# Alternating the two heads of a pair in the prompt attention of a hybrid decoder step

## The chip, the core and the metric

The kernel is one launch on one core of a Trainium2 chip. The metric is the time of one execution on the device in microseconds. TensorE multiplies matrices and transposes into PSUM, VectorE and ScalarE work on rows from SBUF or PSUM, GpSimd on SBUF alone, and SyncE issues transfers. Each engine runs its own instructions in the order in which they are written and waits on semaphores.

## What is computed

The reference is one layer of a decoder: a prompt of 1024 rows and 8 sequences of 8 sampled rows each go through a normalisation, one input projection, two groups of heads (attention and retention), an output projection, an MLP and a final normalisation. What matters here is the attention of the prompt, 8 heads of 64 columns, causal, with three dilated windows:

```python
ATT_BRANCHES = ((128, 1), (512, 4), (2048, 16))
for window, dil in ATT_BRANCHES:
    o, lse = _dilated_branch_prompt(qa, ka, va, window, dil)
    outs.append(o); lses.append(lse)
att = _combine(outs, lses).reshape(B, S, ATT_WIDTH)   # weighted by softmax(lses)
```

Since the branches are combined by their softmax denominators, the kernel does one softmax for each row with a bias that is the logarithm of the number of branches that see a key.

## The kernel before

The kernel is a row of stages: modulation, projection, prompt attention, prompt retention, the sampled rows, output projection, MLP, last normalisation. Only `stage_prompt_attention` matters here.

It takes the heads in pairs: a loop of two rounds (`i`) with two pairs each (`s`), four passes in all. Both heads of a pair lie in one tile of 128 columns. A pass has 16 units (`UNITS`); a unit is one head `h` and one tile `q` of 128 queries. It needs the keys 0 to (q+1)*128, so its width is q+1 tiles of 128, from 1 to 8. `unit(u)` (L672) gives head and query tile of the u-th unit, and all engines call it: it sets the order. Before, units 0 to 7 are the first head with widths 1 to 8, units 8 to 15 the second head with widths 8 down to 1.

A unit goes through these steps:

- scores (TensorE, L734): for each 512 keys three passes (high by high, high by low, low by high part) into PSUM banks 0-1 or 2-3, in turn. It waits until the unit two before has been read from there (`scored`, L728).
- score (VectorE, L838): adds the bias, writes `prob` (three buffers in turn) and takes the maximum; L842 negates it. It waits for `made` of its unit.
- exponent (ScalarE, L791): exponential with the sum of the row.
- normalise (VectorE): reciprocal (L847) and multiply of `prob` by it (L849).
- turn (TensorE, L740): one transpose for each tile of `prob`, into banks 4-5. It waits for the multiply (`prob_done`).
- copy (ScalarE, L813): banks 4-5 to `probT`, two buffers in turn.
- values (TensorE, L746): one matmul for each tile, into banks 6-7, rows 0-63 for the first head and 64-127 for the second.

The order on each engine is written out by hand. TensorE begins a pass with scores of units 0, 1 and 2 and the turn of unit 0. Then its step `u` is: scores of unit u+3, wait for `probT` of unit u, turn of unit u+1, values of unit u. VectorE alternates the score of unit u+1 with the normalisation of unit u; ScalarE the exponent of unit u+1 with the copy of unit u.

In the first pass of a round the last steps have no scores left; in place of those, steps 13 and 14 transpose the queries and the keys of the next pair (`turn_heads`, L755, 8 transposes each). ScalarE then takes the queries after the copy of unit 14 (L797) and the keys after the copy of unit 15 (L801), VectorE the low parts of both after its last multiply (L856, L860, which writes `att_klo`), and the next pass's scores wait for these (L761). In the second pass of a round there is none of this: the next round begins with `turn_heads` when its loop comes round. At a pass's end ScalarE and VectorE write the high and low part of the result (L819, L872) from banks 6-7.

GpSimd does the rotary embedding of each pair's queries and keys (L710 to L713) as soon as its data have been loaded (SyncE, L693); the loads of the third and fourth pair wait until TensorE has ended the pass two before.

Of the kernel before, what the change touches and what calls it, by code (L numbers as in the profile page):

```python
# [30 lines left out]
TT = S // P  # L31
# [610 lines left out]
def stage_prompt_attention(nc, io, ps, ident, mix_hi, mix_lo):  # L642
# [6 lines left out]
    with st.ctx:  # L649
# [21 lines left out]

        def unit(u):  # L672

            h, q = divmod(u, TT)
            return h, (TT - 1 - q if h else q)

        proj = io["proj"][0:S, :].rearrange("(t p) c -> p t c", p=P)
# [39 lines left out]
        def _(pe):  # L717
# [3 lines left out]
            with pe.Fori(0, 2) as i:  # L721
                for s in range(2):
                    base = i * 2 * UNITS + s * UNITS

                    def scores(u):
                        h, q = unit(u)
                        if u >= 2:
                            pe.wait_ge(scored, base + u - 1)  # L728
                        width = (q + 1) * P
                        for c in range(0, width, CH):  # L730
                            e = min(width, c + CH)
                            out = banks(ps, 2 * (u % 2), 2)[:, c:e]
                            for a, (x, y) in enumerate(((q_hi, k_hi), (q_hi, k_lo), (q_lo, k_hi))):
                                mm = pe.matmul(out, x[h][:, q * P:(q + 1) * P], y[:, c:e], start=(a == 0), stop=(a == 2))  # L734
                        mm.then_inc(made, 1)

                    def turn(u):
                        pe.wait_ge(prob_done, base + u + 1)
                        for k in range(unit(u)[1] + 1):
                            mm = pe.transpose(banks(ps, 4, 2)[:, k * P:(k + 1) * P], prob[u % 3][:, k * P:(k + 1) * P], ident[:])  # L740
                        mm.then_inc(prob_turned, 1)

                    def values(u):
                        h, q = unit(u)
                        for k in range(q + 1):
                            mm = pe.matmul(banks(ps, 6, 2)[HD * h:HD * (h + 1), q * P:(q + 1) * P],  # L746
                                           v[s][:, k, HD * h:HD * (h + 1)], probT[u % 2][:, k * P:(k + 1) * P],
                                           start=(k == 0), stop=(k == q))
                        mm.then_inc(pv_done, 1)
# [1436 lines left out]
```

## Time and profile before

| what | before |
|---|---|
| three runs, median | 2006.0 us (2001.94 to 2022.94) |
| span of the profiled execution | 2013.2 us |
| TensorE matmul busy | 1742.1 us, 87% |
| VectorE busy | 759.6 us, 38% |
| ScalarE busy | 465.9 us, 23% |
| GpSimd busy | 469.1 us, 23% |
| prompt attention, from the first scores to the last value product | 441.6 to 637.9 us |

The span runs from the first to the last instruction of one execution that was profiled; the runs are others. "idle before" in a row is the time that the engine stood still just ahead of that instruction, and the arrow names what ended it. Matmuls are pipelined: their shown length reaches into the next one, so a step's length is better read from start to start. PEclk is TensorE's granted clock; 1.00 is 2.4 GHz and 0.50 is 1.2 GHz.

### The profile page before, as it was taken

How to read it: one execution, taken by the hardware profiler on the slowest of the kernel's cores; microseconds unless marked ns; L12 is line 12 of the kernel's file. 1: busy time of each engine (PE TensorE's matmuls, PEld its weight loads, DVE VectorE, ACT ScalarE, POOL GpSimd, SP SyncE). 2: the span in 40 equal slices, each digit the busy share in tenths (PEclk: the TensorE clock that was granted, in tenths of full speed). 3: DMA queues.
4: the chain of work that ended last, by engine and by line, in shares of the span. 5: the costliest groups of instructions: out<-in, count | busy, mean ns of one | idle time of the engine just before them, and what ended most of it. 6: DMA issues, size and time to landing. Idle time of an engine off the chain costs nothing. (4 is left out here: it accounts for less than half of the span.)

```text
span 2013.2 us, 22061 instructions
## 1 busy us (share of the span) xinstructions
PE 1742.1 (87%) x8144; PEld 1337.4 (66%) x8144; DVE 759.6 (38%) x1384; ACT 465.9 (23%) x710; POOL 469.1 (23%) x218
## 2 busy tenths in 40 slices
PE   6599999959896754888889679999999999999990
PEld 1488888847775643444348558888888888888880
DVE  4921122036554744221112343333333333333368
ACT  0422222225553210211112231211111111111111
POOL 0233333220001510000003252222222222222243
PEclk9799999979998655999989889999999999999995
DMA  7544343341102217777451311111111111111114
GB/s 260 189 161 144 139 168 121 116 136 48 58 0 71 80 33 198 205 209 191 123 176 43 111 53 42 42 42 42 42 42 42 52 51 51 50 46 42 42 31 142
DMA packets 135863, 192.86 MB, mean 96 GB/s; under 512 B 9339, under 2 KB 84139, under 8 KB 135604
## 3 DMA queue, kind: packets, MB, share of 16 engines
q1 hardware_dynamic: 123542, 169.16, 27.0%
q10 hardware_dynamic: 12272, 23.07, 3.1%
q8 instruction: 28, 0.46, 0.1%
q14 instruction: 21, 0.17, 0.0%
HBM read 163.20 MB, written 29.00 MB: 95 GB/s over the span
## 5 line engine op out<-in xcount | busy, mean ns | idle before, releaser
L1960 DVE TENSOR_TENSOR res<-res,ps 128x512 f32<-128x512 f32 x256 | 175.7, 688 | 156.2 <-PE ps L2028 155.8
L1800 POOL TENSOR_TENSOR mlp_w_lo<-mlp_w_raw,mlp_w_hi 128x2048 fp32r<-128x2048 f32 x32 | 147.5, 4612 | 336.0 <-ACT mlp_w_hi L1796 333.1
L1993 PE MATMUL ps<-mix_hi,mlp_w_hi 128*128 128x512 f32 x512 | 205.1, 401 | 6.8 <-POOL mlp_w_lo L1800 4.8
L2028 PE MATMUL ps<-mlp_w_hi,mlp_h_hi 128*128 128x512 f32 x512 | 201.1, 393 | 6.2 <-PE ps L1999 5.4
L1993 PE MATMUL ps<-mix_lo,mlp_w_hi 128*128 128x512 f32 x512 | 202.4, 395 | 0.0
L1993 PE MATMUL ps<-mix_hi,mlp_w_lo 128*128 128x512 f32 x512 | 201.8, 394 | 0.0
L2028 PE MATMUL ps<-mlp_w_hi,mlp_h_lo 128*128 128x512 f32 x512 | 199.4, 389 | 0.0
L2028 PE MATMUL ps<-mlp_w_lo,mlp_h_hi 128*128 128x512 f32 x512 | 199.3, 389 | 0.0
L1936 DVE TENSOR_TENSOR mlp_h_lo<-mlp_pos,mlp_h_hi 128x512 fp32r<-128x512 f32 x64 | 65.1, 1018 | 326.6 <-ACT mlp_h_hi L1882 324.4
L557 POOL TENSOR_TENSOR inp_a_lo<-inp_room,inp_a_hi 128x2048 fp32r<-128x2048 f32 x24 | 110.6, 4609 | 216.2 <-ACT inp_a_hi L600 216.2
L579 PE MATMUL ps<-inp_whi,z_hi 128*128 128x512 f32 x384 | 151.5, 395 | 10.6 <-DVE inp_wlo L529 7.8
L579 PE MATMUL ps<-inp_wlo,z_hi 128*128 128x512 f32 x384 | 150.6, 392 | 0.0
L579 PE MATMUL ps<-inp_whi,z_lo 128*128 128x512 f32 x384 | 150.4, 392 | 0.0
L1993 PEld LDWEIGHTS ps<-mix_hi,mlp_w_hi 128*128 128x128 f32 x512 | 97.5, 190 | 29.4 <-POOL mlp_w_lo L1800 5.1
L1856 POOL TENSOR_TENSOR mlp_pos<-mlp_pos 128x512 f32<-128x512 f32 x64 | 66.7, 1042 | 209.6 <-ACT mlp_pos L1888 209.6
L2028 PEld LDWEIGHTS ps<-mlp_w_hi,mlp_h_hi 128*128 128x128 f32 x512 | 96.1, 188 | 29.1 <-issue 8.8
L1993 PEld LDWEIGHTS ps<-mix_hi,mlp_w_lo 128*128 128x128 f32 x512 | 97.5, 190 | 22.5
L1993 PEld LDWEIGHTS ps<-mix_lo,mlp_w_hi 128*128 128x128 f32 x512 | 97.6, 191 | 20.3
L2028 PEld LDWEIGHTS ps<-mlp_w_hi,mlp_h_lo 128*128 128x128 f32 x512 | 96.1, 188 | 20.2
L2028 PEld LDWEIGHTS ps<-mlp_w_lo,mlp_h_hi 128*128 128x128 f32 x512 | 96.1, 188 | 19.5
L1888 ACT ACTIVATE mlp_pos<-ps 128x512 f32<-128x512 f32 x64 | 38.3, 599 | 284.9 <-PE ps L1993 284.9
L537 DVE TENSOR_TENSOR x_s<-ps,x_s 9x256 f32<-9x256 f32 x24 | 9.9, 412 | 242.3 <-ACT x_s L617 242.3
(337 smaller groups left out, 2938.4 us busy)
## 6 DMA issues: line engine op xcount, KB each, us to landing
mlp_w_raw<-in_w_ff SPq DMA_DIRECT2D x32, 1024.0 KB
inp_room<-in_w_ada SPq DMA_DIRECT2D x16, 1024.0 KB
proj<-inp_row ACTq DMA_DIRECT2D x54, 256.0 KB, 2.4
K<-in_cache_k SPq DMA_DIRECT2D x48, 256.0 KB, 6.4
cache_V<-in_cache_v SPq DMA_DIRECT2D x48, 256.0 KB
mod_w<-in_w_ada SPq DMA_DIRECT2D x4, 2048.0 KB, 15.6
inp_room<-in_w_ada_f SPq DMA_DIRECT2D x8, 1024.0 KB
x<-in_w_in ACTq DMA_DIRECT2D x16, 512.0 KB, 6.6
```

The lines of the kernel that those rows point to most:

```text
L537: dve.tensor_tensor(a_row[j % 2], ps[0:NC, 6 + j % 2, 0:AW_CH], a_row[j % 2], ALU.add).then_inc(added, 1)
L557: pool.tensor_tensor(a_lo[:], a_raw[s], a_hi[:].bitcast(F32), ALU.subtract).then_inc(a_ready, 1)
L579: mm = pe.matmul(bank, z[:, k, cols], w[s][:, k, :], start=(k == 0 and a == 0), stop=(k == KT - 1 and a == len(parts) - 1))
L1800: pool.tensor_tensor(lo, raw[:], hi.bitcast(F32), ALU.subtract).then_inc(ready, 1)
L1856: pool.tensor_tensor(x, x, x, ALU.mult).then_inc(sq_done, 1)
L1888: act.activation(pos[u % 2][:], ps[:, u, :], ACT.Relu).then_inc(relu_done, 1)
L1936: dve.tensor_tensor(h_lo[s][:, j, cols], pos[u % 2][:], h_hi[s][:, j, cols].bitcast(F32), ALU.subtract).then_inc(h_ready, 1)
L1960: dve.tensor_tensor(dst, dst, ps[:, 5 + o % 3, :], ALU.add).then_inc(added, 1)
L1993: mm = pe.matmul(ps[:, u, :], w[:, k, j * P:(j + 1) * P], z[:, k, rows], start=(k == 0 and a == 0), stop=(k == KT - 1 and a == 2))
L2028: mm = pe.matmul(out, h, w, start=(a == 0), stop=(a == len(parts) - 1))
```

## The change

`unit(u)` counts differently. The number of a unit is no longer head by head: even units are the first head with widths 1 to 8, odd units the second head with widths 8 down to 1. The widths of a pass are now 1, 8, 2, 7, 3, 6, 4, 5, 5, 4, 6, 3, 7, 2, 8, 1, where they were 1 to 8 and 8 to 1. Nothing else is changed: the steps, the buffers and the semaphores are as they were.

```diff
         def unit(u):
 
-            h, q = divmod(u, TT)
+            q, h = divmod(u, 2)
             return h, (TT - 1 - q if h else q)
```

TensorE, opening of the first pass, before; `att_khi`, `att_klo`, `att_qhi` and `att_qlo` are the high and low parts of keys and queries, the last figure is the number of keys, and x2 means two such rows. Three rows of the same width make one unit's scores (of 512 keys at most).

```order
L734 MATMUL ps<-att_khi,att_qhi 128x256
L734 MATMUL ps<-att_klo,att_qhi 128x256
L734 MATMUL ps<-att_khi,att_qlo 128x256
L728 ISA
L734 MATMUL ps<-att_khi,att_qhi 128x384
L734 MATMUL ps<-att_klo,att_qhi 128x384
L734 MATMUL ps<-att_khi,att_qlo 128x384
L740 MATMUL ps<-ident,att_prob 128x128
```

The same place after, from the second half of the scores of unit 1 on:

```order
L734 MATMUL ps<-att_khi,att_qhi 128x512
L734 MATMUL ps<-att_klo,att_qhi 128x512
L734 MATMUL ps<-att_khi,att_qlo 128x512
L728 ISA
L734 MATMUL ps<-att_khi,att_qhi 128x256
L734 MATMUL ps<-att_klo,att_qhi 128x256
L734 MATMUL ps<-att_khi,att_qlo 128x256
L740 MATMUL ps<-ident,att_prob 128x128
```

Between the scores of unit 0 and the first transpose stood a 2-wide and a 3-wide unit; now an 8-wide one (six passes of 512, of which the last three are shown) and a 2-wide one.

VectorE, opening of a pass, in the difference of the two: the score of unit 1 (L838) and the multiplies (L849) of units 0 and 1.

```order
 L837 MEMSET att_waited 128x1
+L838 ISA att_prob,att_top<-ps,att_bias 128x1024
+L838 ISA att_top 128x1
+L842 TENSOR_SCALAR att_neg<-att_top 128x1
+L847 RECIPROCAL att_inv<-att_total 128x1
+L849 TENSOR_SCALAR att_prob<-att_prob,att_inv 128x128
+L835 REGISTER_ALU
+L837 MEMSET att_waited 128x1
 L838 ISA att_prob,att_top<-ps,att_bias 128x256
 L838 ISA att_top 128x1
 L842 TENSOR_SCALAR att_neg<-att_top 128x1
```

The multiply of unit 0 (128x128) stands behind a score of 1024 keys; before, it stood behind one of 256.

TensorE, end of the first pass of a round, before; `att_qk` are the next pair's queries and keys. The values of unit 14 and 15 stand in one row.

```order
L746 MATMUL ps<-att_probT,att_v 64x128 x4
L771 REGISTER_ALU
L753 ISA
L755 MATMUL ps<-ident,att_qk 128x128 x8
L740 MATMUL ps<-ident,att_prob 128x128 x2
L746 MATMUL ps<-att_probT,att_v 64x128 x3
L771 REGISTER_ALU
L755 MATMUL ps<-ident,att_qk 128x128 x8
L740 MATMUL ps<-ident,att_prob 128x128
L746 MATMUL ps<-att_probT,att_v 64x128 x3
```

The same place after:

```order
L746 MATMUL ps<-att_probT,att_v 64x128 x7
L771 REGISTER_ALU
L753 ISA
L755 MATMUL ps<-ident,att_qk 128x128 x8
L740 MATMUL ps<-ident,att_prob 128x128 x8
L746 MATMUL ps<-att_probT,att_v 64x128 x2
L771 REGISTER_ALU
L755 MATMUL ps<-ident,att_qk 128x128 x8
L740 MATMUL ps<-ident,att_prob 128x128
L746 MATMUL ps<-att_probT,att_v 64x128 x9
```

The turn of unit 14 has 8 transposes in place of 2, and the last row 8 + 1 value products in place of 2 + 1.

## Rows read from the trace of the kernel before

**Rows 1.** The page's first line.

```profile
span 2013.2 us, 22061 instructions
```

**Rows 2.** Windows: second pass, and its middle; span, busy by engine, PEclk, DMA share, GB/s.

```profile
490.33:534.75 44.42, 43.94 (x288) 35.68 (x288) 25.99 (x97) 23.30 (x48) 4.39 (x6) 0.96 0.20 59
494.00:534.00 40.00, 39.99 (x273) 32.75 (x272) 22.68 (x81) 21.59 (x43) 4.39 (x6) 0.99 0.12 35
```

**Rows 3.** Waits of the stage: who waited for whom, us in total, times, longest.

```profile
ACT att_probT L813 <- PE ps L740: 77.5, 62, 2.1
```

**Rows 4.** Timeline of TensorE, first pass: start us, us, instruction.

```profile
459.70 0.93 PE L740 MATMUL ps<-ident,att_prob 128*128 128x128 f32 x7
...
468.11 1.96 PE L746 MATMUL ps<-att_probT,att_v 128*64 128x128 f32 x16
470.00 0.50 PE L734 MATMUL ps<-att_khi,att_qhi 128*128 128x512 f32 x1
...
477.07 0.44 PE L734 MATMUL ps<-att_khi,att_qhi 128*128 128x384 f32 x1
...
477.71 0.71 PE L740 MATMUL ps<-ident,att_prob 128*128 128x128 f32 x5
...
479.80 0.39 PE L734 MATMUL ps<-att_khi,att_qhi 128*128 128x256 f32 x1
...
480.26 0.60 PE L740 MATMUL ps<-ident,att_prob 128*128 128x128 f32 x4
```

**Rows 5.** Timeline of TensorE: end of the first pass, start of the second.

```profile
485.12 0.87 PE L746 MATMUL ps<-att_probT,att_v 128*64 128x128 f32 x6
485.92 1.09 PE L755 MATMUL ps<-ident,att_qk 128*128 128x128 f32 x8
...
487.90 0.43 PE L746 MATMUL ps<-att_probT,att_v 128*64 128x128 f32 x2 [0.20 <-ACT att_probT L813]
490.33 0.33 PE L734 MATMUL ps<-att_khi,att_qhi 128*128 128x128 f32 x1 [2.00 <-DVE att_klo L860]
```

**Rows 6.** Timeline of VectorE: 8-wide scores, the multiplies that follow, a 1-wide multiply.

```profile
456.43 1.22 DVE L838 CUSTOM_DVE_ANT_0 att_prob<-ps,att_bias 128x1024 f32<-128x1024 f32 x1 [1.13 <-issue]
...
457.95 0.69 DVE L849 TENSOR_SCALAR att_prob<-att_prob,att_inv 128x896 f32<-128x896 f32 x1
459.91 1.22 DVE L838 CUSTOM_DVE_ANT_0 att_prob<-ps,att_bias 128x1024 f32<-128x1024 f32 x1 [1.27 <-issue]
...
594.00 0.29 DVE L849 TENSOR_SCALAR att_prob<-att_prob,att_inv 128x128 f32<-128x128 f32 x1
```

**Rows 7.** Timeline of TensorE: two waits in the openings of second and fourth pass.

```profile
491.68 0.69 PE L734 MATMUL ps<-att_khi,att_qhi 128*128 128x384 f32 x1 [0.40 <-DVE att_top L838]
...
594.35 0.48 PE L740 MATMUL ps<-ident,att_prob 128*128 128x128 f32 x1 [0.49 <-DVE att_prob L849]
```

**Rows 8.** Windows at the openings of first, second and fourth pass (columns as rows 2).

```profile
441.63:447.00 5.37, 5.23 (x17) 3.63 (x17) 3.54 (x21) 2.36 (x8) 2.78 (x4) 0.50 0.43 129
491.50:495.20 3.70, 3.52 (x11) 2.29 (x11) 2.83 (x17) 2.13 (x8) 0.00 (x0) 0.54 1.03 309
...
593.30:600.10 6.80, 6.30 (x21) 4.27 (x21) 4.15 (x20) 3.24 (x11) 0.00 (x0) 0.55 0.00 0
```

**Rows 9.** Timeline of ScalarE: an 8-wide exponential, an 8-wide copy, a 2-wide copy.

```profile
457.88 1.15 ACT L791 ACTIVATE att_prob<-att_prob,att_neg 128x1024 f32<-128x1024 f32 x1
...
464.41 1.01 ACT L813 COPY att_probT<-ps 128x1024 f32<-128x1024 f32 x1 [1.70 <-PE ps L740]
...
485.22 0.37 ACT L813 COPY att_probT<-ps 128x256 f32<-128x256 f32 x1 [1.39 <-PE ps L740]
```

**Rows 10.** Timelines of VectorE and GpSimd: 4-wide multiplies, and GpSimd's rotary products.

```profile
478.77 0.49 DVE L849 TENSOR_SCALAR att_prob<-att_prob,att_inv 128x512 f32<-128x512 f32 x1
...
495.56 2.90 POOL L710 TENSOR_TENSOR att_tmp<-att_qk,att_rope 128x256 f32<-128x256 f32 x4 [46.89 <-DMA att_v<-proj]
...
497.81 0.93 DVE L849 TENSOR_SCALAR att_prob<-att_prob,att_inv 128x512 f32<-128x512 f32 x1
```

## The prediction

> **What bounds the kernel now.** I read the page first, then the windows of the attention stage, its waits, and the timelines of its engines. The profiled execution has a span of 2013.2 us [rows 1]; the three runs shown have a median of 2006.0, 7.2 us less, and lie between 2001.94 and 2022.94. I make the sum as a difference on the span and put it on the median. The change touches only the prompt attention, which runs from about 441.6 to 637.9 us, a tenth of the span, in four passes, one for each head pair. In the middle of a pass TensorE is the bound, fully so: 39.99 us busy in a stretch of 40.00 [rows 2]. ScalarE's copies wait for TensorE's transposes 62 times, 77.5 us in all [rows 3]; the others are ahead of TensorE there, or wait for it. So an order of units can gain or lose only where TensorE waits: at a pass's opening, at its end and at the boundary between two passes. All four passes have the same 16 units before and after, with the same widths, so TensorE's instructions are the same in number and shape. Below, "n-wide" is a unit of n tiles of 128 keys, and S, T and V are its scores, its transposes and its value product.
>
> **Lengths from the rows.** From start to start at the full clock, V of an 8-wide unit takes 470.00 - 468.11 = 1.89 us, S of a 3-wide 0.64, S of a 2-wide 0.46 [rows 4]; V of a 3-wide takes 485.92 - 485.12 = 0.80 [rows 5]. The line through the two V's is 0.15 + 0.218 per tile: 0.37 for one tile, 0.58 for two. VectorE starts a score pass 0.21 us after TensorE has gone on to its next instruction (459.91 against 459.70), and comes 1.52 us after the start of an 8-wide pass (456.43 to 457.95) to the multiply of the unit before [rows 4, 6].
>
> **The opening.** Before, the widths are 1, 2, 3, 4: every chain is short, and TensorE waits there four times in the four passes: 0.40 in the second, 0.51 in the third, 0.40 and 0.49 in the last, 1.8 us together (two of the four stand in [rows 7]). Now they are 1, 8, 2, 7.
> Step 1: T of unit 0 needs its multiply, and VectorE's program has the 8-wide score of unit 1 ahead of that. After S of unit 1 this takes 0.21 + 1.52 + 0.35 = 2.08 us, the last from the start of a 1-wide multiply to TensorE's transpose (594.00 to 594.35) [rows 6, 7]. TensorE has only S of unit 2 to do in it: 0.46 at the full clock, 0.92 at half. The openings run at a granted clock of 0.50 to 0.55, the lower level, 1.2 GHz, for nearly all of it [rows 8], so the wait is 2.08 - 0.92 = 1.16 (1.62 at the full clock).
> Step 2: T of unit 1 needs ScalarE's 8-wide exponential, which starts 1.45 us after the score (456.43 to 457.88) and takes 1.15 and some 0.1 for its sum [rows 6, 9], and an 8-wide multiply (an estimate of 0.76, from 0.29 for one tile [rows 6] and 0.49 for four [rows 10]). TensorE meanwhile has S of the 7-wide unit 3. At half clock that covers it, at full clock 0.4 us is left. I take 0.2.
> Step 3: V of unit 1 needs the 8-wide copy of probT, 1.01 us [rows 9], with about 0.16 of starting and signalling; V of unit 0 and S of the 3-wide unit 4 give 0.37 + 0.64 = 1.01 of cover, so 0.17 is waited.
> That is 1.5 us for each pass, 6.1 for four, less the 1.8 that goes: 4.3. Most of it lies in stretches at half clock. If such a stretch keeps its length, work that moves behind it runs twice as fast, so a wait in it costs half of itself. I give back half: 4.3 - 2.15 = 2.1.
>
> **The clock.** At half clock stand 5.4, 3.7, 6.7 and 6.8 us at the four openings [rows 8] (the third, 542.8 to 549.5, is like the last). The short one is that of a pass whose opening had one wait of 0.40 us; the last had two. With 1.5 us of waits in all of them I expect 6.8 in each: 1.4 + 3.1 = 4.5 us more at half clock, 2.2 us of time.
>
> **The end of a pass.** The widths are now 7, 2, 8, 1 where they were 4, 3, 2, 1. T of the 2-wide unit 13 comes behind an 8-wide score again; TensorE has the 7-wide T and only a 1-wide S ahead of it, and I make that 0.2 us late, 0.8 over four passes. V of unit 14 needs an 8-wide copy (1.17 with its starting): in the first and third pass the next pair's 8 transposes (0.93) fill the time beside V of unit 13, in the second and fourth only that V, 0.58, does: 0.59 waited, 1.2 in two passes.
>
> **The boundary.** After the first and third pass ScalarE goes from the copy of unit 14 to the next pair's queries, the copy of unit 15 and the keys, then VectorE splits the keys, and TensorE's next S waits for it, 2.00 us [rows 5]. That chain starts with a copy of 1.01 in place of 0.37 [rows 9], so it is 0.64 longer. TensorE's work beside it grows: V of 2, 8 tiles (0.58 + 1.89) for V of 3, 2 (0.80 + 0.58), 1.09 more. The wait shrinks by 0.45, twice: -0.9. Between the second and third pass everything hangs on the last V alone, in both orders.
>
> **The middle** I cost at nothing. From unit 4 on two neighbours hold 9 or 10 tiles, so TensorE's step is about 2.6 us each time, while VectorE's share of a step is at most some 2 and ScalarE's 1.6. What covers each copy is V of the unit before and an S: at unit 3 it is 0.58 + 0.81 against 1.07, so 0.3 to spare, at the next wide units more. Without that cover, each wide unit would pay what unit 14 does.
>
> **GpSimd.** Its rotary work for the next pair lies in the opening of the second pass too (495.56) and slows a multiply there: 0.93 us against 0.49 for four tiles [rows 10], 0.44 more. In the new order an 8-wide multiply comes by then. If the surcharge is fixed, it is 0.44 again and mostly hidden in step 2; if in proportion, 0.75 becomes 1.42. I take the fixed one, hidden in two passes, and leave 0.9 for the upper bound. The Trainium skill, "SBUF — State Buffer", section "SBUF: two separate sides", has the port pair that VectorE and GpSimd share as an exclusive lock held for a whole instruction, so that the later one blocks and does not merely slow. By that rule the surcharge is at most the rest of one GpSimd instruction, 2.90 / 4 = 0.72 us here, whatever the width; by proportion the sum would be some 0.5 us higher. The row of 0.44 lies within the rule, but no row here has an 8-wide multiply beside GpSimd.
>
> **The sum.** 2.1 + 2.2 + 0.8 + 1.2 - 0.9 = 5.4 us longer: 2018.6 on the span, 2011 on the median. From below: the waits of step 1 alone (4 x 1.16 less 1.8, half given back: 1.4), the ends 1.2, the boundary -0.9, and the two long stretches as short as the short one, -3.1: -1.4. From above: full-clock waits of 2.2 in each opening, GpSimd 0.9, less 1.8, nothing given back: 7.9; the ends 2.0, the boundary 0, and 3.1 us more at half clock in each pass beyond that of before, 6.2: 16.
>
> **The rivals.** *The middle stalls too* (slower): the narrow unit ahead of a wide one doesn't cover the wide one's copy or its multiply. It begins once ScalarE is 0.3 us later than I make it at unit 3. Priced with unit 14's 0.59 at the 8 wide units of each of four passes it is 19 us beside the 5.4: 2030. Against it, ScalarE and VectorE have a third of each step free. *The openings stay at half clock for longer than any now*: a wait of over 1 us is longer than those of the trace. Up to the upper bound: 2016 to 2022. *Nothing, or a small gain*: the 8-wide S keeps TensorE at work where 2- and 3-wide ones left gaps, the half-clock stretch ends sooner, and the boundary is shorter: 2003 to 2007. It decides when the last two stretches are some 3 us shorter each. For it speaks that before, TensorE was idle at just these places; against it, that the new first wait is more than twice the old. A gain of 20 us isn't in reach: the four passes hold no such idle time.
>
> **Chances.** My forecast (2 to 10 us longer) 0.58, nothing or a small gain 0.18, longer at half clock 0.14, the middle stalls 0.08, others 0.02. The range takes in the bounds, -1.4 and 16, and a little for the runs' own scatter on the low side: 2003 to 2022. 1% is 20 us, about what a measurement of this kernel can tell from no change. Only the stalling middle passes it: slower 0.08, faster 0.02, within 0.90.
>
> **What would show it.** Right: in each opening one wait of TensorE of 1.1 to 1.7 us before the first transpose, put down to VectorE's multiply (L849); waits before L746 put down to L813 of some 0.2 at unit 1 and 0.6 at the end of the second and fourth pass; no idle time in the middle; the wait for the split keys at the two inner boundaries about 1.5 us. Wrong: waits at L740 or L746 in the middle, half clock in the middle of a pass, or waits of VectorE on ScalarE that add up.

## The result and the profile after

The changed kernel takes 2023.8 us (median of 20 runs, 2016.1 to 2031.3), the kernel before 2014.3 over as many runs (2001.9 to 2022.9). The ratio is 1.0045, with a 95% interval from 1.0028 to 1.0062: 9 us longer, within 1%, and above the forecast range, which ended at 2022. The direction was as forecast, and so was the kind of loss in the attention stage; where the number was put, and how large it was, were not.

The page of the changed kernel, first line and TensorE's (share of the span, instructions); before, the span was 2013.2 us [rows 1] and TensorE 1742.1 us busy:

```profile
span 2023.3 us, 22061 instructions
PE 1747.0 (86%) x8144; PEld 1343.1 (66%) x8144; DVE 755.9 (37%) x1384; ACT 463.5 (23%) x710; POOL 469.7 (23%) x218
```

Windows of the changed kernel's attention stage and of the middle of its second pass (columns as in rows 2). The same window of before is in the second fence.

```profile
441.19:642.20 201.01, 183.89 (x1200) 151.38 (x1200) 111.92 (x396) 103.41 (x205) 13.19 (x18) 0.94 0.12 35
505.00:534.00 29.00, 28.98 (x203) 23.95 (x201) 17.22 (x68) 16.00 (x33) 0.00 (x0) 1.00 0.05 15
```

```profile
441.64:637.50 195.86, 184.20 (x1199) 149.91 (x1200) 113.56 (x396) 105.71 (x205) 12.96 (x18) 0.94 0.12 36
```

The stage is 5.15 us longer, at the same work and the same granted clock of 0.94. The middle is as full as before: 28.98 of 29.00 us, at the full clock. So the difference is waits of TensorE. Its timeline shows them, here from the first pass's opening to the third's (to be held against rows 5 and 7):

```profile
446.67 0.48 PE L740 MATMUL ps<-ident,att_prob 128*128 128x128 f32 x1 [1.27 <-DVE att_prob L849]
492.21 0.33 PE L734 MATMUL ps<-att_khi,att_qhi 128*128 128x128 f32 x1 [2.00 <-DVE att_klo L860]
496.11 0.33 PE L740 MATMUL ps<-ident,att_prob 128*128 128x128 f32 x1 [1.55 <-DVE att_prob L849]
498.07 1.86 PE L740 MATMUL ps<-ident,att_prob 128*128 128x128 f32 x8 [0.41 <-DVE att_prob L849]
536.35 0.32 PE L740 MATMUL ps<-ident,att_prob 128*128 128x128 f32 x1 [0.60 <-ACT att_probT L813]
545.90 0.44 PE L734 MATMUL ps<-att_khi,att_qhi 128*128 128x128 f32 x1 [4.50 <-DVE att_klo L860]
551.35 0.33 PE L740 MATMUL ps<-ident,att_prob 128*128 128x128 f32 x1 [1.52 <-DVE att_prob L849]
553.30 1.06 PE L740 MATMUL ps<-ident,att_prob 128*128 128x128 f32 x8 [0.39 <-DVE att_prob L849]
```

Each opening has its wait of 1.27 to 1.55 us before the first transpose; the second and third pass have 0.4 more before the turn of the 8-wide unit; the last 8-wide copy costs 0.60 in the second pass (0.60 again in the fourth); it stands before L740 and not before L746, as the wait for that copy comes ahead of the next turn. All of TensorE's waits inside the stage come to 16.97 us, those of before to 11.52: 5.4 more, which is the stage's 5.15 within the reading of modelled ends.

The other half of this execution's 10.1 us lies behind, in the retention stage, whose code is untouched. From its first transpose to its last, after and before:

```profile
662.90:753.20 90.30, 71.14 (x311) 56.82 (x312) 53.36 (x154) 16.72 (x17) 32.93 (x16) 0.59 0.10 30
```

```profile
658.10:743.30 85.20, 66.05 (x312) 52.64 (x312) 55.38 (x154) 16.83 (x17) 32.34 (x16) 0.64 0.11 33
```

The same 311 or 312 matmuls, at a lower mean clock: 0.59 against 0.64. Whether this belongs to the change was the first question of the experiments.

### The profile page after: what moved, and what is told of

It is laid out like the page before. It is cut to its first block and busy times, and to the rows that moved or that the text cites. A ratio compares the mean times of both kernels' runs of the same rounds, so it can differ in the third digit from the quotient of the medians.

```text
span 2023.3 us, 22061 instructions
## 1 busy us (share of the span) xinstructions
PE 1747.0 (86%) x8144; PEld 1343.1 (66%) x8144; DVE 755.9 (37%) x1384; ACT 463.5 (23%) x710; POOL 469.7 (23%) x218
```

## The experiments

Ratios are to the kernel before, with 95% intervals. Every run lists its span and mean granted clock; 2 x (1 - clock) x span is its time at half clock (1.2 GHz). From run to run of one kernel a microsecond more at half clock goes with 0.34 us more span, so two kernels can also be compared at equal half clock, where runs of one kernel scatter by 1 to 2 us instead of 3 to 6. That figure is named with each experiment as "at equal half clock". It is a fit, good to about 1 us for a kernel with 12 runs, and it takes for granted that such a microsecond costs as much in every kernel.

### The changed kernel again

The program is the same.

> The changed kernel once more. In its first profile the attention stage was about 5 us longer than before (five pieces of waiting at the openings and ends) and the retention stage behind it, from its first transpose to its last, 90.1 us in place of 84.8, since TensorE stood longer at half clock there. Theory A: both belong to the change (the retention stage starts some 5 us later and meets the clock differently each time): this profile shows again an attention stage 4 to 6 us longer and a retention stage of 89 to 91 us, span about 2023. Theory B: only the attention part belongs to it, the retention stage differs from execution to execution: here it may be 83 to 87 us and the span 2017 to 2020.

Ratio 1.0045 [1.0020, 1.0069]. The profiled execution has the attention stage of 200.77 us again and a retention stage of 77.9 us, 12 us shorter than in the first profile of the same program:

```profile
441.73:642.50 200.77, 183.60 (x1199) 151.14 (x1200) 111.90 (x396) 103.30 (x205) 13.11 (x18) 0.94 0.12 35
```

```profile
664.10:742.00 77.90, 51.96 (x311) 42.76 (x312) 56.51 (x154) 16.73 (x17) 33.01 (x16) 0.78 0.11 34
```

The span is 2013.2 us, as long as that of the kernel before in its profile. So theory B holds for the retention stage, which is even shorter than the 83 us that theory B allowed: its 78 to 90 us are a matter of the execution (clock 0.78 or 0.59), while the attention stage is 5 us longer both times.

### VectorE normalises unit 0 first

```diff
                     score(0)
+                    normalise(0)
                     for u in range(UNITS):
                         if u + 1 < UNITS:
                             score(u + 1)
-                        normalise(u)
+                        if u:
+                            normalise(u)
```

> The changed order, with one thing more: VectorE normalises unit 0 before it takes the 8-wide score of unit 1. Theory 1 (the opening wait of 1.3 to 1.55 us is the multiply of unit 0 queued behind that score): the wait before the first transpose falls below 0.3 us in each of the four passes, the wait of 0.4 before the turn of unit 1 stays or grows to 0.6, and the time falls by 3 to 5 us against the changed kernel, to a ratio of 1.002 to 1.003 against before. Rival (the wait is the 8-wide scores themselves and the half clock, or it only moves to the next transpose): no shorter opening, ratio 1.0045 again.

Ratio 1.0041 [1.0022, 1.0060]; at equal half clock 8.4 us longer than before, where the changed order alone is 6.8. TensorE's opening of the second pass:

```profile
492.75 0.33 PE L740 MATMUL ps<-ident,att_prob 128*128 128x128 f32 x1 [0.27 <-DVE att_prob L849]
493.93 0.50 PE L734 MATMUL ps<-att_khi,att_qhi 128*128 128x512 f32 x1 [0.86 <-DVE att_top L838]
497.01 1.94 PE L740 MATMUL ps<-ident,att_prob 128*128 128x128 f32 x8 [1.58 <-DVE att_prob L849]
```

The rival holds. The wait before the first transpose shrinks from 1.55 to 0.27 as meant, but the time moves on: 0.86 before the scores of unit 3, which need the bank of the 8-wide unit 1 (VectorE's score of it now starts later), and 1.58 before its turn, 2.7 us where there were 1.96. Some 0.5 of the 1.58 is GpSimd's work beside that multiply, since the third and fourth pass wait 1.03 there; but all four openings together wait 8.1 us too, where the changed kernel's wait 6.4. The queue on VectorE was where the wait showed, not why it was there. What is left as a reason, argued from these rows and not varied by itself, is the chain: an 8-wide unit as second one puts a score, an exponential and a multiply of 1.2, 1.15 and 0.75 us in a row while TensorE has one narrow unit's work.

### Only the opening, and only the end

The opening alone (widths 1, 8, 2, 7, then 3 to 8 and 6 to 1), and the end alone (1 to 6, 8 to 3, then 7, 2, 8, 1). The first:

```diff
-            h, q = divmod(u, TT)
-            return h, (TT - 1 - q if h else q)
+            return [(0, 0), (1, 7), (0, 1), (1, 6), (0, 2), (0, 3), (0, 4), (0, 5),
+                    (0, 6), (0, 7), (1, 5), (1, 4), (1, 3), (1, 2), (1, 1), (1, 0)][u]
```

> Only the opening of each pass is as in the change (widths 1, 8, 2, 7, then 3 to 8 of the first head and 6 to 1 of the second); the ends are those of before. If the openings carry the loss in the attention stage: waits of 1.3 to 1.55 us before the first transpose and 0.4 before the second, stage 4 us longer than before, ratio about 1.002 to 1.004. If the ends carry it: stage at most 1.5 us longer.

Ratio 0.9996 [0.9975, 1.0018]. The waits are those of the changed kernel (`unit` is a line shorter here, so the lines of kernel.py are one lower):

```profile
493.42 0.33 PE L739 MATMUL ps<-ident,att_prob 128*128 128x128 f32 x1 [1.55 <-DVE att_prob L848]
495.38 1.07 PE L739 MATMUL ps<-ident,att_prob 128*128 128x128 f32 x8 [0.40 <-DVE att_prob L848]
```

At equal half clock it is 5.8 us longer than before, of the changed kernel's 6.8: by that measure the opening carries most of the loss. And yet the time is that of before: its runs are 292.5 us at half clock (+-7) where those of before are 309 (+-3). In its profile the attention stage is 197.6 us, 1.7 above that of before in the first profile, with 0.96 of clock:

```profile
439.22:636.80 197.58, 180.48 (x1199) 147.98 (x1200) 112.21 (x396) 104.53 (x205) 12.83 (x18) 0.96 0.12 36
```

Neither expectation foresaw that: the waits are as long, and the time isn't longer. The attention stage stands 14.8 us at half clock in this profile, where it was 22.6 before; why it is less, here and in the rest of the kernel, no run shows.

The second, the end alone, in place of the same two lines:

```diff
+            return [(0, 0), (0, 1), (0, 2), (0, 3), (0, 4), (0, 5), (1, 7), (1, 6),
+                    (1, 5), (1, 4), (1, 3), (1, 2), (0, 6), (1, 1), (0, 7), (1, 0)][u]
```

> Only the end of each pass is as in the change (widths 1 to 6 of the first head, 8 to 3 of the second, then 7, 2, 8, 1). By the prediction's terms: 0.2 us lost at the turn of the 2-wide unit, 0.6 at the last copy in the second and fourth pass, 0.45 gained at the two inner boundaries: stage 1 us longer than before, ratio 1.000 to 1.001. If the ends carry the loss: 3 us or more longer, ratio 1.0015 or above.

Ratio 1.0020 [1.0000, 1.0040]; at equal half clock 1.5 us longer. The ratio is what was expected if the ends carry the loss, but the attention stage isn't 3 us longer: it is 192.9 us in the profile, 3 us shorter than in the first profile of before, with 0.96 of clock. One wait of 0.60 in the second and fourth pass, as in the changed kernel, none before the 2-wide turn, and the boundary unchanged:

```profile
489.46 0.33 PE L733 MATMUL ps<-att_khi,att_qhi 128*128 128x128 f32 x1 [2.00 <-DVE att_klo L859]
...
532.19 0.32 PE L739 MATMUL ps<-ident,att_prob 128*128 128x128 f32 x1 [0.60 <-ACT att_probT L812]
```

So 5.8 + 1.5 is about the 6.8 of the whole: within the fit's 1 us the two parts add up at equal half clock.

### A later start of what lies behind

The order of before; at the end of the stage ScalarE copies a dead buffer (N = 5, 2 or 9 times; `pad` is a semaphore of its own), so that all later stages start later.

```diff
+            act.wait_ge(mix_done, 4)
+            for j in range(N):
+                act.copy(prob[0][:], probT[0][:]).then_inc(pad, 1)
+                act.wait_ge(pad, j + 1)
```

> The order of before, and after the last pass ScalarE makes five copies of 128x1024 (1.02 us each and their signals, about 5.3 us) before the attention stage ends: everything behind starts 5.3 us later and the attention itself is as before. Each run lists its mean granted clock, so the us at half clock can be taken out: over the runs so far a us more at half clock goes with 0.31 us more time, and at equal half clock the change is 6.9 us longer, the rest (1.8 of 8.7) is half clock. Theory S (a later start of the stages behind meets the clock worse): 7 to 10 us longer, with 5 to 12 us more at half clock and a retention stage nearer 90 than 85 us. Rival T (a later start only shifts): 5.3 us longer, half clock within 4 us of that of before.

> As the last with two copies, about 2.1 us. Theory S: the time does not follow the delay, half clock may move either way, by more than 4 us. Rival T: 2.1 us longer (ratio 1.001), half clock within 4 us of before.

> Five copies once more, for the same question. Theory S: half clock 8 us above before again (about 318 us), time 7 us longer. Rival T: half clock 306 to 313 us, time 5 us longer. The retention stage of its profile may be anything from 78 to 90 us by either.

> The order of before with nine copies at the end of the attention stage, about 9.5 us. Five copies gave 4.2 us more at equal half clock and 8 us more at half clock, two copies 1.9 us and 3 us, with an uncertainty of 4 to 5 us on the half clock. Theory S (a later start costs the stages behind half clock): half clock 8 us or more above before again. Rival T (a later start only shifts, and the difference was the spread of executions): half clock within 4 us of before, time 9 us longer.

| copies | us between the two stages, profile | ratio | mean span against before | us at half clock against before |
|---|---|---|---|---|
| 0 | 20.6 | | 2012.4 +-1.1 | 309.0 +-3.0 |
| 2 | 23.1 | 1.0014 [0.9990, 1.0038] | +3.1 +-2.8 | +3 +-9 |
| 5 | 26.6 and 26.9 | 1.0032 [1.0004, 1.0061], 1.0028 [1.0004, 1.0052] | +6.6 +-2.3 | +7.5 +-6.6 |
| 9 | 30.3 | 1.0068 [1.0045, 1.0091] | +12.3 +-3.0 | +17.0 +-8.7 |

By the signs set down for it, theory S came true with nine copies (17 us more at half clock), and two of its three signs came with the first five (7 us longer, 9 us more at half clock); rival T's bound of 4 us on the half clock held for two copies alone. But the retention stage took 78.0 to 87.6 us in the four profiles, no longer than without a delay, and theory S was badly posed: TensorE stands idle in the added time, and most of that is itself at half clock (22.4 us of the 26.6, in the first profile, against 16.4 of 20.6), where TensorE has no work to be slowed. With the added time taken off, 1.5 us (five copies) and 7.5 us (nine) are left, with uncertainties of 7 and 9. The times follow the delays of 2.5, 6.1 and 9.7 us within their uncertainty. A later start by itself shifts; that it also costs clock isn't shown, and can't be excluded below some 3 us.

### Before and after once more

> The kernel before once more, as a yardstick for the others and for a second profile. Ratio within 0.998 to 1.002; attention stage 194 to 197 us; retention stage anywhere from 78 to 90 us if it depends on the execution, 85 if it is a property of the kernel.

Ratio 0.9987 [0.9957, 1.0016]. Attention stage 193.7 us, retention stage 82.8.

> The changed kernel a third time. At equal half clock 6.9 us longer than before again if the waits carry it; half clock near 316 us (6 us above before) if the change brings it there, near 310 if that was chance. Attention stage 200 to 202 us as in both other profiles, since its half clock was 22.6 and 22.9 us there; if it is 197 or below, the length at half clock in the openings is by chance too.

Ratio 1.0045 [1.0023, 1.0068], for the third time. Its profile has a span of 2007.3 us, below that of before in the first profile, with a retention stage of 77.9 us; the attention stage is 200.5 us. The attention stage of the order of before, in the six profiles that have it (before, again, and with the delays), is 192.2 to 196.8, mean 194.5; of the changed order, in three, 200.5 to 201.0. TensorE's waits in it are 10.0 to 11.7 against 17.0. Over all runs the changed kernel is 9.1 us +-1.8 longer in span, 6.8 at equal half clock, and is 6.8 us +-4.9 longer at half clock.

### An order with wide units at the end

In place of the same two lines:

```diff
+            return [(0, 0), (0, 5), (0, 4), (0, 7), (0, 6), (0, 3), (0, 2), (0, 1),
+                    (1, 1), (1, 0), (1, 2), (1, 3), (1, 5), (1, 6), (1, 7), (1, 4)][u]
```

> Another order of the same units: widths 1, 6, 5, 8, 7, 4, 3, 2, 2, 1, 3, 4, 6, 7, 8, 5. If what an order costs or saves are TensorE's waits at the opening and the boundary: an opening with 6- and 5-wide units after one narrow unit leaves TensorE work and waits under 0.5 us in all, and wide value products at the end cover ScalarE's taking of the next queries, so that the wait of 2.00 us at the two inner boundaries falls below 0.5: 2.5 to 6 us less waiting, at equal half clock 3 to 6 us shorter than before, ratio 0.997 to 0.999. Rival (the wait at the boundary is ScalarE's and VectorE's chain and stays, whatever TensorE has to do): boundary about 2 us, ratio 1.000 or above.

> The order with wide units at the end once more: 7 us shorter than before last time, of which 2.4 at equal half clock and the rest from 15 us less at half clock. If the waits and the half clock of the attention stage carry it, ratio 0.995 to 0.998 again and an attention stage of 188 to 190 us; if the half clock was chance, ratio 0.998 to 0.999.

Ratios 0.9965 [0.9940, 0.9990] and 0.9959 [0.9935, 0.9984]: 8 us shorter than before (spans, mean of both). TensorE at the first boundary and the opening behind it:

```profile
483.91 3.05 PE L745 MATMUL ps<-att_probT,att_v 128*64 128x128 f32 x26
487.25 0.32 PE L733 MATMUL ps<-att_khi,att_qhi 128*128 128x128 f32 x1 [0.29 <-PE ps L745]
...
489.76 0.50 PE L733 MATMUL ps<-att_khi,att_qhi 128*128 128x512 f32 x1 [0.86 <-DVE att_top L837]
...
491.58 0.33 PE L739 MATMUL ps<-ident,att_prob 128*128 128x128 f32 x1 [0.57 <-DVE att_prob L848]
```

The value products of an 8-wide and a 5-wide unit cover ScalarE's and VectorE's chain: 0.29 us of waiting where there were 2.00 [rows 5]. The opening's waits are 1.43 in this pass, above the 0.5 that I expected. The stage waits 9 us in place of 11, at equal half clock the kernel is 2.7 us shorter, and the rest of the gain goes with the clock: 292.8 us +-3.9 at half clock, 16 fewer, with 0.97 in the stage (188.6 us in both profiles):

```profile
440.46:629.10 188.64, 179.20 (x1199) 147.49 (x1200) 112.61 (x396) 106.34 (x205) 13.68 (x18) 0.97 0.13 38
```

## Why the prediction was wrong, step by step

The kind of loss was right, and so were the sizes of its waits. Three steps failed: the time that the sum was put on, the half that was given back, and the clock. And some 3 us of the loss had no term.

**The time it was put on.** The sum was made against a span of 2013.2 us and then put on a median of 2006.0, "7.2 us less". That median was of three runs that spread over 21 us. A run's time is 1.8 us above its span (2014.99 and 2013.2 for the profiled run of the first repetition), so the profiled execution was about a 2015.0, above the median of three, and it was the better centre: 20 runs have 2014.3. The same 5.4 us put on the execution's own time is 2020.4. The measured difference of 9 us lies between the bounds of -1.4 and 16; this step alone moved the forecast and its range some 8 us down and left 2023.8 outside.

**The opening**, 1.5 us in each pass, 6.1 for four. Step 1 was 1.16 at half clock and 1.62 at the full: measured 1.27 twice at half clock (first and fourth pass), 1.55 and 1.52 at the full. Step 2 was nothing at half clock and 0.4 at the full, taken as 0.2: measured 0 twice, 0.41 and 0.39. The 0.17 of step 3 isn't there. The four openings thus wait 6.4 us, and the 1.8 of before are gone: 4.6 for a forecast 4.3. As sizes steps 1 and 2 were right, at either clock; which clock they would meet was not. As a reason step 1 was half right: with the multiply moved ahead the wait went elsewhere.

**The half that was given back**, -2.15. This step failed, and first in its premise that most of the waits lie at half clock. Windows of the changed kernel, one at the opening of each pass and one behind that of the second:

```profile
441.20:450.40 9.20, 7.93 (x25) 6.67 (x26) 4.69 (x18) 2.39 (x7) 4.20 (x6) 0.50 0.42 127
494.50:498.20 3.70, 1.75 (x9) 1.26 (x9) 3.22 (x13) 1.90 (x5) 0.97 (x1) 1.00 0.66 199
498.20:501.60 3.40, 3.40 (x13) 2.66 (x13) 1.76 (x5) 1.63 (x2) 3.32 (x6) 0.50 0.02 5
549.50:554.40 4.90, 2.99 (x19) 2.20 (x18) 4.38 (x17) 1.89 (x5) 1.18 (x2) 1.00 0.64 193
597.30:604.00 6.70, 5.43 (x19) 4.56 (x19) 4.34 (x16) 2.38 (x7) 0.00 (x0) 0.50 0.00 0
```

TensorE's idle time in the second and third pass (1.95 and 1.91 us) lies wholly at the full clock; in the second pass the clock falls only after that idle time, in the third it was at half from 546.0 to 549.4, ahead of it. Only the first and the fourth opening wait at half clock, 2.54 us of 6.4. Of the 5.4 us by which all waits grew, 1.5 lie there, so by the prediction's own reasoning 0.7 could come back and not 2.15. Measured, the stage is longer by 5.15 us for waits that are 5.4 us longer; the opening alone, with the same waits, makes the kernel 5.8 us longer at equal half clock. Next to nothing is given back.

**The clock**, +2.2. It failed too: for 6.8 us in every opening stand 9.2, 3.4, 3.4 and 6.8. The attention stage has 22.2 to 22.9 us at half clock after the change, 22.6 in the first profile of before and 18.2 to 29.0 (mean 21.8) in the six. The forecast was a rule from one execution, and others of the order of before break it: the fourth opening stood 3.4 us at half clock with two waits (0.39 and 0.23, before again), the second 6.8 with one of 0.33 (five copies, again). That +2.2 and -2.15 cancel, so that the sum of 5.4 equals the 5.4 us of waits measured in the first pair, is luck.

**The end of a pass**, 0.8 + 1.2. The last copy was right: 0.60 twice. The 0.2 at the turn of the 2-wide unit isn't there.

**The boundary**, -0.9. Measured -0.4: before, TensorE waited 0.20 and 2.00 us there [rows 5], after 2.00. The chain grew by 0.64 as worked out (5.85 us from the end of the turn of unit 14 to the next scores, 5.21 before), but TensorE's work beside it grew by 0.84 us, not by the 1.09 that the line through two lengths gave.

**The middle** at nothing was right: 28.98 us busy of 29.00. The rival of the stalling middle fell.

**GpSimd.** The surcharge on the 8-wide multiply, for which the upper bound had 0.9 us, hardly came (0.82 us for 0.75 in the first pass), but not because the two didn't meet. In the second pass VectorE's 8-wide multiply had just started when GpSimd's first rotary product did; the multiply took its 0.75 us as it does alone, and the product paid, 1.28 us where the next one takes 0.73:

```profile
497.17 0.75 DVE L849 TENSOR_SCALAR att_prob<-att_prob,att_inv 128x1024 f32<-128x1024 f32 x1
497.23 1.28 POOL L710 TENSOR_TENSOR att_tmp<-att_qk,att_rope 128x256 f32<-128x256 f32 x1 [49.23 <-DMA att_v<-proj]
```

In the kernel that normalises unit 0 first the 8-wide multiply paid: 1.29 us, 0.54 more. Before, so did one of a single tile, in the third pass, 0.83 us for 0.29 [rows 6], 0.54 more too:

```profile
495.58 1.29 DVE L849 TENSOR_SCALAR att_prob<-att_prob,att_inv 128x1024 f32<-128x1024 f32 x1
```

```profile
543.86 0.83 DVE L849 TENSOR_SCALAR att_prob<-att_prob,att_inv 128x128 f32<-128x128 f32 x1
```

In these two rows the surcharge doesn't go by width. Both lie within 0.72 us, which the prediction worked out as an estimate of the bound from the rule of the Trainium skill, "SBUF — State Buffer", section "SBUF: two separate sides".

**The sum.** Without the two clock terms the steps give 4.3 + 2.0 - 0.9 = 5.4, and the waits measured 5.4 in the first pair of profiles, 6.1 in the mean of all. The stage is 6.3 us longer in the mean. The time is 9 us longer. What the sum had no term for is the rest, some 3 us (+-2.5): it goes with 6.8 us +-4.9 more at half clock over the whole kernel. The delays don't show that a later start makes it, no profile places it, since the retention stage differs by 12 us between executions of one program, and its cause stays open.

## What to carry to other kernels

An order of units that is free in the middle is paid at its two ends, as here: look there for the moment at which the busiest engine has only a narrow unit's work while the longest unit goes through the others, and where possible end on wide units, whose work covers the next group's preparation. Whether a wait is cheap because it lies at half clock depends on where the clock stands at that moment, and a new order moves the waits and the clock alike. Moving a queued instruction ahead helps only if what it waited behind isn't the chain itself. And put a sum on the profiled execution's own time, or on enough runs: three runs of a kernel that scatters by 1% can miss its median by as much as the change is worth.

## What the runs showed of the hardware

One program's retention stage took 90.3 us in one execution and 77.9 in two others, with the same matmuls; the granted clock was 0.59 and 0.78. That is 12 of the 16 us between the longest and the shortest of the three profiles of the changed kernel (2023.3 and 2007.3 us), whose attention stages lie within 0.5 us. TensorE's clock stood at half in this stage for 33.5 to 73.3 us over all profiles, also in stretches without idle time, as in the first profile of before, where TensorE is busy for 16.60 of 16.60 us at 0.50:

```profile
672.40:689.00 16.60, 16.60 (x48) 11.45 (x48) 13.79 (x32) 0.22 (x1) 12.23 (x6) 0.50 0.00 1
```

Waits as long as the changed kernel's came with 9 us more time in its order and with none in the order with its opening alone, whose runs stood 16 us less at half clock than those of before. The lengths of the waits alone don't tell which it will be.
